# Twelve expert weight buffers and two result buffers in a hybrid attention and expert layer, with weight loads in whole rows and the x tiles loaded later

**Trace summary.** One profiled execution on the slowest core, in us unless ns is written; L12 is line 12 of the kernel. 1 busy time (PEld: TensorE's weight loads), 2 busy tenths in 40 slices (PEclk: granted clock), 3 DMA queues, 4 the chain that ended last, 5 costly groups with the idle time before them and its releaser, 6 DMA issues. The chain is left out here.

```text
span 1021.5 us, 15664 instructions; the slowest of 8 cores (988.3 to 1021.5 us)
## 1 busy us (share of the span) xinstructions
PE 722.6 (71%) x5100; PEld 424.7 (42%) x5100; DVE 535.8 (52%) x1042; ACT 372.5 (36%) x694; POOL 350.8 (34%) x341
## 2 busy tenths in 40 slices
PE   0368899999999979999564337774877657586300
PEld 0234444445555534446342125553555445354200
DVE  0247856548888886445345534552544435453353
ACT  0365533236767622445354122221222212122072
POOL 5000000015555410111404537744555557543300
PEclk9999999999999989999878658987888879787755
DMA  9995799589999867889998447999999998997299
GB/s 178 217 250 99 124 156 172 107 109 109 109 134 127 97 115 234 167 217 162 163 272 177 151 160 149 190 189 207 199 181 200 203 212 164 189 182 146 31 313 346
DMA packets 61620, 176.41 MB, mean 173 GB/s; under 512 B 15319, under 2 KB 15831, under 8 KB 57056
## 3 DMA queue, kind: packets, MB, share of 16 engines
q0 software_dynamic: 34864, 102.51, 64.5%
q1 hardware_dynamic: 24464, 68.46, 20.9%
q10 hardware_dynamic: 2208, 4.38, 1.4%
HBM read 223.64 MB, written 76.05 MB: 293 GB/s over the span
## 5 line engine op out<-in xcount | busy, mean ns | idle before, releaser
L397 PE MATMUL ps<-s_B 128*128 128x512 bf16 (+1 forms) x968 | 210.3, 367 | 1.1 <-DVE s_B L1021 0.9
L1444 POOL DMA_INDIRECT acc_rows<-s_B,s_slst x64 | 102.0, 1594 | 132.9 <-DVE s_B L1267 123.4
L684 PE MATMUL ps<-s_B 128*128 128x256 bf16 x1088 | 129.9, 280 | 5.7 <-issue 3.4
L397 PEld LDWEIGHTS ps<-s_B 128*128 128x128 bf16 x968 | 90.8, 98 | 97.9 <-issue 10.5
L684 PEld LDWEIGHTS ps<-s_B 128*128 128x128 bf16 x1088 | 108.2, 100 | 32.6 <-issue 15.4
L894 ACT ACTIVATE s_B<-ps,s_B,s_A 128x256 bf16<-128x256 bf16 x136 | 65.7, 564 | 150.8 <-PE ps L670 129.1
L670 PE MATMUL ps<-s_identb,s_B 128*128 128x128 bf16 x544 | 46.7, 252 | 98.2 <-DMA s_B<-h_rows,s_slst 95.5
L817 ACT ACTIVATE s_B<-ps 128x512 bf16<-128x512 f32 (+1 forms) x184 | 84.4, 536 | 70.5 <-PE ps L538 70.5
L1242 DVE TENSOR_SCALAR s_B<-ps,s_A,s_B 128x256 bf16<-128x256 bf16 x136 | 46.5, 406 | 106.7 <-PE ps L670 104.7
L699 PE MATMUL ps<-s_B 128*128 128x512 bf16 x272 | 83.3, 461 | 16.6 <-DVE s_B L1250 16.3
L1365 POOL TENSOR_TENSOR s_B<-s_B,s_m 128x512 bf16<-128x512 bf16 x60 | 67.9, 1150 | 70.9 <-ACT s_B L817 70.9
(11 more groups left out here) (181 smaller groups left out, 973.9 us busy)
## 6 DMA issues: line engine op xcount, KB each, us to landing
s_B<-wmoe POOLq DMA_DIRECT2D x28, 768.0 KB, 27.4
w_cast<-wmoe POOLq DMA_DIRECT2D x12, 1536.0 KB, 21.3
s_B<-w_cast SPq DMA_DIRECT2D x11, 1536.0 KB, 26.0
s_B<-x SPq DMA_DIRECT2D x27, 512.0 KB, 12.5
s_B<-wada POOLq DMA_DIRECT2D x12, 1024.0 KB, 24.3
s_B<-wmoe POOLq DMA_DIRECT2D x6, 1536.0 KB, 22.4
s_B<-win POOLq DMA_DIRECT2D x8, 1024.0 KB, 13.3
acc_rows<-s_B SPq DMA_DIRECT2D x16, 512.0 KB, 12.4
```

The lines of the kernel that those rows point to most:

```text
L397: ins = e.matmul(out, lhsT=w[:, k, c0:c0 + n], rhs=x(k), start=k == 0, stop=k == 7)
L684: ins = e.matmul(ps[UB[q]][:, j * 256:(j + 1) * 256], lhsT=wup_v(b)[:, k, c0:c0 + 128], rhs=xgT[s % 2][:, k, :], start=k == 0, stop=k == 7)
L1444: e.indirect_dma_start(out=acc_d, out_offset=bass.IndirectOffsetOnAxis(ap=idx_col(SEQ[p], h)[0], axis=0), in_=yb[p % NY][h], in_offset=Non ...
```

**Starting point.**

- times, us: 1032.1, 1056.94, 1024.1 (median 1032.1)
- profiled execution: 1023.08 us, span 1021.5 us on core 3; cores 988.3 to 1021.5 us
- PE, PEld busy: 722.6 us (71%), 424.7 us (42%)
- DVE, ACT, POOL busy: 535.8 us (52%), 372.5 us (36%), 350.8 us (34%)
- DMA queue q0 (GpSimd's, software): 34864 packets, 102.51 MB, 64.5% of 16 engines
- DMA queue q1 (hardware): 24464 packets, 68.46 MB, 20.9% of 16 engines
- stages of core 3: front to about 80 us, gate behind attention from about 383 us, first expert transposes at 601.6 us, last scatter issued at 959.9 us, final norm to 1021.5 us

**Task.**

```python
def rmsnorm(x, g):
    xf = x.astype(jnp.float32)
    return (xf * lax.rsqrt(jnp.mean(xf * xf, axis=-1, keepdims=True) + NORM_EPS)).astype(x.dtype) * g

def token_mixer_latent(h, k_ctx, v_ctx, cos, sin, w_in, w_conv, b_conv, w_a, w_b, sink, w_o):
    b, cg, xin, q, k, v, ga, gb = split_in(h @ w_in)
    ya = short_conv_branch(b, cg, xin, w_conv, b_conv, w_a)
    # q, k rotated; each query block of 128 reads 3 blocks of keys and all context keys
    yb = window_attention(apply_rope(q), apply_rope(k), v, k_ctx, v_ctx, sink) @ w_b
    return (jax.nn.sigmoid(ga) * ya + jax.nn.sigmoid(gb) * yb) @ w_o

def hierarchical_moe(h, w_group, b_group, w_router, b_router, w_up, w_down):
    # top-1 of 4 groups, top-2 of its 8 experts; combine: (tokens, 32) gate weights
    ...
    for e in range(N_EXPERTS):
        a, u = jnp.split(t @ w_up[e], 2, axis=-1)
        y = y + combine[:, e:e + 1] * ((jax.nn.silu(a) * u) @ w_down[e])
    return y.reshape(shp)

def reference(...):                         # D_MODEL 1024, SEQ 2048, BATCH 8, 32 experts of width 256
    sh1, sc1, g1, sh2, sc2, g2 = jnp.split(silu(c) @ w_ada + b_ada, 6, axis=-1)
    hc = modulate(rmsnorm(ctx, norm1_g), csh1, csc1)        # shift and scale of c_ctx
    k_ctx, v_ctx = context_kv(hc, w_in)
    h = modulate(rmsnorm(x, norm1_g), sh1, sc1)
    x = x + g1 * token_mixer_latent(h, k_ctx, v_ctx, ...)
    h = modulate(rmsnorm(x, norm2_g), sh2, sc2)
    x = x + g2 * hierarchical_moe(h, ...)
    return rmsnorm(x, final_g)
```

**Change tried.**

- Twelve `wx` buffers instead of ten. The two new ones are in two parts (`SPLIT`), the up and the down weights in different places: 0 to 4 and 4 to 6 of six units of 1024 elements.
- The set of direct experts is another one, still twenty: 11, 14 and 19 are in, 13, 15 and 20 are out. Experts 10 and 11 are loaded before the expert stage.
- In the expert stage a direct expert is loaded in one transfer of whole rows (two for the split buffers), one step after its buffer comes free, where it was two transfers of half rows at two steps.
- The two conversions in the gate move ahead, one into the rope stage and one into attention.
- Two pairs of result buffers instead of three. `FG`, the final gain, lies elsewhere and is loaded behind `v_ov`.
- x tiles 4 to 7 wait for the last modulation weights, 8 to 13 for the query weights, all on SyncE's queue; ScalarE loads none.

```diff
@@ -127,10 +127,10 @@
         d_pc = [sem("d_pc%d" % i) for i in range(8)]
         d_xw = [sem("d_xw%d" % i) for i in range(6)]
         d_hr = [sem("d_hr%d" % i) for i in range(4)]
-        d_wx = [sem("d_wx%d" % i) for i in range(10)]
-        d_wb = [sem("d_wb%d" % i) for i in range(10)]
+        d_wx = [sem("d_wx%d" % i) for i in range(12)]
+        d_wb = [sem("d_wb%d" % i) for i in range(12)]
         d_xg = [sem("d_xg%d" % i) for i in range(3)]
-        d_yb = [sem("d_yb%d" % i) for i in range(3)]
+        d_yb = [sem("d_yb%d" % i) for i in range(2)]
         p_md, p_tr, p_rp, p_rot, p_kv, p_cx, p_b, p_sc, p_gl, p_yl, p_pv = [
             sem("p_" + n) for n in ("md", "tr", "rp", "rot", "kv", "cx", "b", "sc", "gl", "yl", "pv")]
         p_gb, p_wo, p_n2, p_lg, p_pf, p_xt, p_up, p_dn = [sem("p_" + n) for n in ("gb", "wo", "n2", "lg", "pf", "xt", "up", "dn")]
@@ -148,17 +148,20 @@
         def expert_of(s):
             return (s % 4) * 8 + s // 4
 
-        DIRECT = (0, 1, 2, 3, 4, 5, 10, 12, 13, 15, 16, 18, 20, 21, 23, 24, 26, 28, 29, 31)
+        DIRECT = (0, 1, 2, 3, 4, 5, 10, 11, 12, 14, 16, 18, 19, 21, 23, 24, 26, 28, 29, 31)
         PRE = [s for s in range(NE) if s not in DIRECT]
         assert len(PRE) == NPC
         SEQ = list(range(NE)) + list(range(NE, NE + NST))
         NS = NE + NST
-        NPIECE_W = 2
-        NB = 10
+        NB = 12
+        SPLIT = (10, 11)
         BF = [s in PRE for s in SEQ]
 
+        def wparts(b):
+            return ((0, 4), (4, 6)) if b in SPLIT else ((0, 6),)
+
         def wx_ready(p):
-            n = sum((NPIECE_W if 5 < SEQ[q] < NE and not BF[q] else 1) for q in range(p % NB, p + 1, NB) if BF[q] == BF[p])
+            n = sum(len(wparts(p % NB)) for q in range(p % NB, p + 1, NB) if BF[q] == BF[p])
             return (d_wb if BF[p] else d_wx)[p % NB], 16 * n
 
         def w8(i):
@@ -328,8 +331,6 @@
                         yield "tr", row
                         router.append(row)
                     row = sq = t
-                if i in (12, 21):
-                    yield "pc", i
                 if i in DX_AT:
                     yield "dx", DX_AT[i]
             yield "early", 0
@@ -349,22 +350,35 @@
             yield "m2e", 6
             yield "m2e", 7
 
-        O_WX = [O_E, O_KV, O_HT, O_HT + 12288, O_MT, O_MT + 12288, O_HT + 24576, O_WS, O_MD + 4096, O_PB]
+        O_WX = [O_E, O_KV, O_HT, O_HT + 12288, O_MT, O_MT + 12288, O_HT + 24576, O_WS, O_MD + 4096, O_PB, O_QO, O_QO + 8192]
+        O_WD = [O_WS + 12288 if b == 10 else O_UC + 12288 if b == 11 else o + 8192 for b, o in enumerate(O_WX)]
         assert NB == len(O_WX)
-        wx = [rg(o, 6144) for o in O_WX]
 
         def wup_v(s):
-            return wx[s][:, 0:4096].rearrange("p (k n) -> p k n", n=512)
+            return rg(O_WX[s], 4096).rearrange("p (k n) -> p k n", n=512)
 
         def wdn_v(s):
-            return wx[s][:, 4096:6144].rearrange("p (f n) -> p f n", n=1024)
+            return rg(O_WD[s], 2048).rearrange("p (f n) -> p f n", n=1024)
+
+        def wx(b, a0, a1):
+            return rg(O_WD[b], 2048) if (a0, a1) == (4, 6) else rg(O_WX[b], (a1 - a0) * 1024)
+
+        def w_f32(x, a0, a1):
+            return wmoe_d[expert_of(x) * 128:expert_of(x) * 128 + 128, a0 * 1024:a1 * 1024]
+
+        def w_conv(x, a0, a1):
+            r0 = expert_of(x) * 768
+            return wc16_d[r0:r0 + 768, 0:1024].rearrange("(p a) n -> p a n", a=6)[:, a0:a1, :]
+
+        def wxa(b, a0, a1):
+            return wx(b, a0, a1).rearrange("p (a n) -> p a n", n=1024)
 
         NG = 3
         xg = [[rg(O_UC + (2 * i + h) * 2048, 1024) for h in range(2)] for i in range(NG)]
         xgT = [rg(O_MT + 24576 + i * 4096, 2048).rearrange("p (k n) -> p k n", n=256) for i in range(2)]
-        yb = [[rg(o + h * 4096, 1024, F32) for h in range(2)] for o in (O_WS + 16384, O_QO + 8192, O_CS)]
+        yb = [[rg(o + h * 4096, 1024, F32) for h in range(2)] for o in (O_WS + 16384, O_CS)]
         NY = len(yb)
-        FG = rg(O_QO, 1024, F32)
+        FG = rg(O_TM + 6144, 1024, F32)
         TB = (0, 1); UB = (2, 3); DB = (4, 5, 6, 7)
         LOADS_AT = {}
         for j in range(NB, NS):
@@ -372,14 +386,10 @@
                 LOADS_AT.setdefault((j - NB) * 28 // (NS - 1 - NB), []).append(j)
         OV_AT = {24: (32,), 27: (33,)}
         assert SEQ[32] == NE and SEQ[33] == NE + 1
-        PIECES_AT = {}
+        F32_AT = {}
         for j in range(NB, NS):
             if SEQ[j] not in PRE and SEQ[j] < NE:
-                for i in range(NPIECE_W):
-                    s0 = j - NB + 1 + i
-                    while s0 in PIECES_AT:
-                        s0 += 1
-                    PIECES_AT.setdefault(s0, []).append((j, i))
+                F32_AT.setdefault(j - NB + 1, []).append(j)
 
         def idx_col(s, h):
             if s < NE:
@@ -714,12 +724,6 @@
             e.dma_start(out=cst[:], in_=cs_d).then_inc(d_cs, 16)
             e.wait_ge(d_cc, 16)
             e.activation(out=scb[:, :, :].rearrange("p k s -> p (k s)"), in_=ccs[:], func=AF.Silu).then_inc(a_scb, 1)
-            def x_load(t):
-                e.dma_start(out=xs[t], in_=x_d[t * 128:(t + 1) * 128, :]).then_inc(d_x[t // 2], 16)
-
-            e.wait_ge(d_ws[2], 16)
-            x_load(5)
-            x_load(7)
 
             def stats(g, h):
                 for t in GT[g][2 * h:2 * h + 2]:
@@ -747,9 +751,6 @@
             e.wait_ge(v_pre, 1)
             stats(0, 0)
             stats(0, 1)
-            e.wait_ge(d_ms, 16)
-            for t in (9, 11, 13):
-                x_load(t)
             e.wait_ge(v_pre, 2)
             modulated(0, 0)
             modulated(0, 1)
@@ -866,9 +867,8 @@
                     e.wait_ge(p_gb, 2 * NGU)
                     for p in (8,):
                         i = PRE.index(SEQ[p])
-                        r0 = expert_of(SEQ[p]) * 768
                         e.wait_ge(d_pc[i % 8], 16 * (i // 8 + 1))
-                        e.dma_start(out=wx[p].rearrange("p (a n) -> p a n", a=6), in_=wc16_d[r0:r0 + 768, 0:1024].rearrange("(p a) n -> p a n", a=6)).then_inc(d_wb[p], 16)
+                        e.dma_start(out=wxa(p, 0, 6), in_=w_conv(SEQ[p], 0, 6)).then_inc(d_wb[p], 16)
                 elif what == "rt" and arg[1] == 1:
                     q = arg[0]
                     gsh = f_gsh[:, 0:CHK[q][1], :]
@@ -1254,7 +1254,7 @@
                     e.wait_ge(d_lst, 16)
                     for i in range(2):
                         e.wait_ge(d_xw[i], XW_ALL[i])
-                if s == 2:
+                if s == 1:
                     for i in range(NH):
                         e.wait_ge(d_hr[i], 64)
                 if SEQ[s] == NE:
@@ -1302,8 +1302,8 @@
                 done[0] = min(done[0] + n, NPC)
 
             def direct(p):
-                r0 = expert_of(p) * 128
-                e.dma_start(out=wx[p], in_=wmoe_d[r0:r0 + 128, :]).then_inc(d_wx[p], 16)
+                for a0, a1 in wparts(p):
+                    e.dma_start(out=wx(p, a0, a1), in_=w_f32(p, a0, a1)).then_inc(d_wx[p], 16)
 
             def win_load(i, w):
                 e.dma_start(out=WSr[i], in_=win_d[w * 128:(w + 1) * 128, :]).then_inc(d_ws[i], 16)
@@ -1332,7 +1332,9 @@
             e.wait_ge(p_rp, 7)
             win_load(2, W_CX1)
             m2_load(0)
-            e.wait_ge(p_rp, 12)
+            e.wait_ge(p_rp, 11)
+            precast(1)
+            e.wait_ge(p_rp, 16)
             precast(1)
             e.wait_ge(p_rp, 20)
             win_load(0, W_B)
@@ -1373,7 +1375,7 @@
                 if i == 16:
                     e.wait_ge(p_gl, 16)
                     win_load(3, W_GB0)
-                if i in (1, 4, 7, 10, 13, 17, 20, 23):
+                if i in (1, 4, 7, 10, 13, 17, 20, 23, 26):
                     precast(1)
             e.wait_ge(p_yl, 32)
             win_load(1, W_GB1)
@@ -1381,9 +1383,7 @@
             direct(1)
 
             for what, arg in behind_gate():
-                if what == "pc":
-                    precast(1)
-                elif what == "dx":
+                if what == "dx":
                     if arg == 2:
                         e.wait_ge(p_gb, 32)
                     elif arg == 3:
@@ -1403,11 +1403,15 @@
                     e.wait_ge(p_gb, 2 * NGU)
                     m2_load(6)
                     m2_load(7)
+                    e.wait_ge(d_xw[4], xw_done(10))
+                    e.wait_ge(d_xw[5], xw_done(11))
+                    direct(10)
                 elif what == "row" and arg == 15:
                     e.wait_ge(p_wo, 32)
                     for i in range(NG):
                         for h in range(2):
                             e.memset(xg[i][h], 0.0).then_inc(g_z, 1)
+                    direct(11)
                 elif what == "rt" and arg[1] >= 8:
                     q, k = arg[0], arg[1] - 8
                     t0, n = CHK[q]
@@ -1463,13 +1467,13 @@
                 for j in OV_AT.get(s, ()):
                     x = SEQ[j]
```

(23 more changed lines are left out.)

**Effect.** Change in run time: +0.67%.

The kernel after takes 1034.58 us (median of 20 runs, 1029.02 to 1096.84) against 1029.4 us (median of 20) for the kernel before: a ratio of 1.0067, 95% interval 1.0044 to 1.0090. That is slower by 0.7%, about 7 us. Runs in which one half of the chip was disturbed are in these two medians but left out of all ratios, and two profiled executions of experiments, disturbed on cores 4 to 7, are read on cores 0 to 3 alone.

A forecast was written before the change was run, and what follows sets the result against it. It took the software DMA queue to bound the expert stage, with gathers behind weight loads. Terms -26 +6 +3 +5 -2 -4 = -18 us took 1032 to 1014 us, range 994 to 1033.

The forecast's parts named there:

- -26, +3 and +5: Expert stage: 12 instead of 14 direct loads, up to 26 us off; lumps delaying gathers 3 us; two result buffers 5 us.
- The start: Before the expert stage: two early loads nearly fit free DMA time, but last dispatch writes stand behind the second; +6 us.
- 23 us of room: Free DMA time from 560 to 610 us, read from a DMA share of 0.53, where the two early loads nearly fit.
- Fewer loads in the stage: Expert stage: 12 instead of 14 direct loads at 13 us each, converted loads staying at eight; up to -26 us.
- loads in one lump: Expert stage: loads issued by step 20 and not 23, in lumps of 1.5 MB that delay gathers; +3 us.
- a load's engine time, 13 us: Price of one 1.5 MB expert load, from 8.6 us per MB moved by the queue between 240 and 385 us.
- Two result pairs instead of three: Expert stage: VectorE needs the scatter of two steps ago, while the queue stays fed; +5 us.
- The wait that the forecast looked for: Expert stage: VectorE waiting for the scatter of two steps ago, some 21 us back, where a half load lands in 27.4 us.
- Two conversions out of the gate: Gate: 26 us of DMA leave a stretch with share 1.0; PE's 14.6 us of row transpose waits shrink by 2 us.
- x tiles behind the query weights: Front: x tiles out of the way of modulation weights, for which PE waits 37.6 us; gives 4 us.
- The wait that the forecast wanted to shorten: Front: PE's wait for modulation weights, 37.6 us, to shrink by 4 us.

**Why the prediction was wrong.**

The forecast was 18 us faster; the kernel is 0.7% slower (ratio 1.0067, interval 1.0044 to 1.0090), about 7 us. **The main cause is the late start of the expert stage.** The loads of experts 10 and 11 were put on GpSimd's DMA queue ahead of the last dispatch writes. These small writes fill the slot list in DRAM, which says which token rows each expert takes; ScalarE's queue loads it when they have landed, and the first gathers wait for that. With these two loads moved behind the first three gathers and nothing else changed, the ratio fell to 1.0000 (0.9966 to 1.0034). With two transfers of the same size added at the same two places to the kernel before, it rose to 1.0194 (1.0121 to 1.0268). Why these two cost more than the two loads is not known; they write to DRAM and not to SBUF.

That the gain of 18 us did not come has a second cause of about the same size: the stage was forecast 18 us shorter (-26, +3 and +5) and came out 5.3 us shorter. The late start accounts for 11 us of the miss, the stage for 13 us, and what lies ahead for about 6 us.

The hops from write to scatter, in microseconds, each the difference between medians of the 8 cores, or of cores 0 to 3 where the row says so:

| | last dispatch write issued | to list load | to first gather | to first scatter | stage |
|---|---|---|---|---|---|
| before | 580.7 | 5.3 | 4.5 | 17.8 | 345.1 |
| after | 580.8 | 14.2 | 9.6 | 21.1 | 339.8 |
| after, two loads behind the gathers | 581.4 | 6.9 | 4.7 | 18.0 | 341.9 |
| before, two more transfers ahead | 577.2 | 27.1 | 9.3 | 18.2 | 345.6 |
| after, cores 0 to 3 | 578.9 | 16.1 | 9.6 | 21.6 | 342.1 |
| after, expert 11 loaded in the stage, three result pairs, cores 0 to 3 | 576.9 | 2.9 | 9.6 | 23.0 | 347.6 |

The first hop as the median of the cores' own values is 5.5, 13.2, 5.6 and 24.5 us in the first four rows. The last row has only the load of expert 10 ahead of the last writes: the first hop is short again, and the two behind it stay long. Moving the load of expert 11 alone, with nothing else changed, was not tried.

Point by point:

1. **The start: forecast +6 us, measured +17.4 us.** This step failed in its size. It named the right wait (the last dispatch writes stand behind the second load) but took its price from capacity: the DMA engines were 47% idle from 560 to 610 us, 23 us of room for 26 us of loads. The order of the transfers counts as well: in the same stretch ran the chain of dispatch writes, list load and gathers, in which each link waits for the one before. On core 3, the DMA view of 560 to 600 us, before and then after:

```profile
q1 hardware_dynamic: 2959, 6.36, 46.5%
q0 software_dynamic: 682, 0.12, 2.5%
...
s_B<-w_cast SPq DMA_DIRECT2D x3, 1536.0 KB, 10.8
...
s_slst<-slot_list ACTq DMA_DIRECT2D x1, 64.0 KB, 2.4
```

```profile
q0 software_dynamic: 1198, 2.50, 50.1%
q1 hardware_dynamic: 2059, 4.32, 40.5%
...
s_B<-w_cast SPq DMA_DIRECT2D x3, 1536.0 KB, 23.8
...
s_slst<-slot_list ACTq DMA_DIRECT2D x1, 64.0 KB, 8.3
```

   GpSimd's queue went from 2.5% of the engines to 50.1%, and a converted expert lands in 23.8 us instead of 10.8, the 64 KB of the slot list in 8.3 us instead of 2.4. The trace shows the list's writers and loader in the kernel before and then after, with first and last issue:

```profile
L1417 POOL DMA_INDIRECT slot_list<-s_pay,s_posi x32: 967/972/1122, 491.3 to 588.5; - x32
L885 ACTq DMA_DIRECT2D s_slst<-slot_list x1: 402/402/402, 594.2 to 594.2; - x1
```

```profile
L1421 POOL DMA_INDIRECT slot_list<-s_pay,s_posi x32: 966/972/1117, 498.7 to 577.8; - x32
L885 ACTq DMA_DIRECT2D s_slst<-slot_list x1: 402/402/402, 594.8 to 594.8; - x1
```

   From the last write to the list load it is 5.7 us before (588.5 to 594.2) and 17.0 us after (577.8 to 594.8). On this core the dispatch writes were issued 10.7 us earlier, and all of it was lost again. The two early loads themselves are not what the list load met: in the trace they land at 572.6 and 590.3 us, and it is issued at 594.8 us. It ran beside SyncE's loads of converted experts, which had been pushed back: the last of them lands at 607.7 us, and at 595.1 us in the kernel before. On the 8 cores the list load took 7.5 to 10.1 us after the change and 1.9 to 4.5 us before. So of the 17.4 us, 8.9 us are writes that land late, and 8.4 us are the two hops behind them. The Trainium skill, "DMA: Bandwidth & Descriptors", sections "Two DMAs through the same engine are not ordered" and "Queues, rings and completion order", says that descriptors of one queue start in order on a DMA engine, and that an engine takes turns between queues packet by packet. The trace agrees with the first: the writes behind the loads in the same queue are waited for 17.0 us and not 5.7. It agrees with the second in that the list load, beside another busy queue, took 8.3 us and not 2.4, and landed (603.2 us) before the last of the large loads; that the turns go packet by packet no run here shows.

2. **Fewer loads in the stage: forecast -26 us, and +3 us for loads in one lump; measured -5.3 us for the stage, with all else that changed in it.** The traffic did fall: the DMA share times the length of the stage went from 321 to 303 us of 16 engines (medians of the 8 cores), 18 us and not 26. The step that failed was to take a load's engine time, 13 us, for its price on the path. Time from one step's scatter to the next one's, in order, medians of the 8 cores:

```
before  12.2  7.1  7.1  7.1  7.0 11.7 11.1 10.5 12.1 14.5  8.8 12.4  9.9  8.8  8.2 13.2  8.4
         8.8  9.0 13.7 10.8 12.7  8.1  8.4 12.1 13.1 17.6  8.1  7.9 11.6  7.8  8.5  6.9
after   12.2  6.5 10.9  6.5 16.3  7.7 17.9  8.2 14.8 12.8  6.7 16.5  7.1 15.1 14.6  6.5 11.1
         7.1 15.3 14.6  7.8 13.5  6.4  7.7  6.7 14.3  7.7  6.8  8.2  6.4  6.7  7.9  6.8
```

   Without a load of GpSimd's queue a step takes about 7.0 us. Count the values from 0: after the change the long ones are 2, 4, 6, 8, 9, 11, 13, 14, 16, 18, 19, 21 and 25, each one behind a step at which a whole expert is loaded (1, 3, 5, 7, 8, 10, 12, 13, 15, 17, 18, 20, and 24 for an overflow expert). What a stage has above 33 steps of 7.0 us, less the 5.2 us that the first value has above 7.0 in both kernels, is 109 us before, for 16 loads (14 and two overflow experts): 6.8 us each. After, it is 104 us for 14 loads, 7.4 us each. By this estimate, which puts the whole excess down to these loads, two loads fewer were worth 14 us and not 26, and 14 loads at 0.6 us more each took 8 us back. The forecast also misread how the loads had lain: before, the code issues one half load at each of the steps 1 to 28, and not up to 23; after, whole loads are packed into steps 1 to 20. With half loads again and all else as after the change, the stage was 4.0 us shorter; the ratios, 1.0033 (0.9999 to 1.0067) and 1.0067, do not part clearly, so that the lump is what makes a load dearer is likely and not shown. With the loads spread over 26 steps the long steps moved with them (up to 19 us), and on four cores the stage was 7.4 us shorter, which is not clear of zero in the time either.

3. **Two result pairs instead of three: forecast +5 us, measured nothing that can be told from zero, nor from 5 us.** Two pairs alone in the kernel before gave 1.0034 (0.9987 to 1.0080), about -1 to +8 us, with a stage of 341.9 us against 345.1 in the one execution that was profiled, the shortest of ten. The wait that the forecast looked for is there: 133.1 us on core 3 after the change, 157.8 us (median) in the kernel with two pairs alone. It stands beside another wait. One step of the kernel after shows this:

```profile
722.75 2.73 DVE L1267 SCALAR_TENSOR_TENSOR s_B<-ps,s_slst,s_B 128x512 f32<-128x512 f32 x4 [9.63 <-DMA acc_rows<-s_B,s_slst]
...
724.24 1.86 PE L680 MATMUL ps<-s_identb,s_B 128*128 128x128 bf16 x16 [6.76 <-DMA s_B<-h_rows,s_slst]
```

   VectorE sat idle 9.63 us until the scatter landed, and PE 6.76 us until its gathered rows did, within 2 us of each other: both the scatter and the gather were issued behind the same weight load in one queue (at 707.5 us). With the third pair back (and eleven expert buffers) VectorE's wait was gone, and the stage was no shorter: 347.6 us on four cores against 342.1, with one load more in it. So VectorE's waits for scatters, 158 us with two pairs alone, cost at most some 8 us of time, the upper end of that interval.

4. **Two conversions out of the gate: forecast -2 us, measured -7 us there and +7 us ahead of it.** From the first gate matmul to the last dispatch write it is 208.5 us before and 201.6 us after. But attention begins 7.0 us later, behind the stretch in which one of the two conversions now stands ahead of modulation and projection weights in the same queue (this was read from the trace and not tried alone). What remains is about 0 and not -2. The stretch from 150 to 200 us (microseconds, then busy time of PE, PEld, DVE, ACT and POOL, PEclk, DMA share, GB/s), before and then after:

```profile
150.00:200.00 50.00, 49.05 (x341) 23.81 (x340) 29.89 (x49) 16.78 (x24) 3.17 (x6) 1.00 0.88 153
```

```profile
150.00:200.00 50.00, 45.73 (x289) 21.44 (x288) 26.45 (x40) 16.80 (x24) 3.17 (x6) 0.97 0.96 162
```

   PE is busy 45.73 us instead of 49.05, at a DMA share of 0.96 instead of 0.88. PE's timeline has one wait for modulation weights (line 407) that was not there, and a slower group of matmuls right behind it; the same group before, and then after:

```profile
162.63 10.52 PE L397 MATMUL ps<-s_B 128*128 128x512 bf16 x48
```

```profile
165.79 0.94 PE L407 MATMUL ps<-s_scb,s_B 128*128 128x2 bf16 x32 [3.32 <-DMA s_B<-wada]
166.59 12.21 PE L407 MATMUL ps<-s_B 128*128 128x512 bf16 x48
```

   The wait is 3.3 us, and the 48 matmuls behind it took 1.7 us more, with a granted clock of 0.89 from 165 to 180 us and 1.00 before the wait. Together they are 5.0 of the 5.6 us by which attention begins later on this core.

5. **x tiles behind the query weights: forecast -4 us, measured 0.** PE's timeline before, and then after:

```profile
59.42 1.81 PE L446 MATMUL ps<-s_B 128*128 128x512 bf16 x4 [4.89 <-DMA s_B<-win]
...
76.48 1.80 PE L446 MATMUL ps<-s_B 128*128 128x512 bf16 x4 [1.46 <-DVE s_B L948]
```

```profile
50.72 1.02 PE L456 MATMUL ps<-s_B 128*128 128x512 bf16 x4 [1.32 <-DMA s_B<-win]
...
73.30 1.86 PE L432 MATMUL ps<-s_identb,s_B 128*128 128x128 bf16 x16 [8.33 <-ACT s_B L748]
...
76.52 1.87 PE L456 MATMUL ps<-s_B 128*128 128x512 bf16 x4 [1.36 <-DVE s_B L948]
```

   The first query matmuls come 8.7 us earlier (50.72 for 59.42 us), but the transposes of the next four x tiles then wait 8.33 us (line 432), because their tiles were loaded later. The next matmuls start at 76.52 us, before the change at 76.48 us. The wait that the forecast wanted to shorten did not shorten: PE waits for modulation weights 40.6 us in all, 3.3 us of it the wait of point 4, where it waited 37.6 us.

The sum: +17.4 us for the start, -5.3 us for the stage, and about 0 for all that lies ahead. This makes some 12 us; the spans differ by 9.3 us in these two executions (medians don't add exactly), and the times by about 7 us in 20 runs each, as the profiled execution of the kernel before lay under its median (1023.08 us for 1029.4).

**What to carry to other kernels.**

Idle DMA time in front of a stage is not free when a chain of small dependent transfers runs in it. Before a large load is moved there, ask which small transfer is issued behind it on the same queue, and put the load behind the last link of that chain: here this order alone was worth 0.7%. A wait that a change brings is not its cost (with two result pairs alone VectorE waited 158 us, and the time grew by 0.8% at the most); look whether another engine waits for the same thing at the same time.

**What the runs showed of the hardware.**

From the issue of the last dispatch write, 128 short rows on GpSimd's queue, to the issue of the load that waits for it, 5.5 us pass with nothing large ahead of it in that queue, 13.2 us with two loads of 1.5 MB ahead, and 24.5 us with two conversions of 1.5 MB from DRAM to DRAM ahead (medians of the 8 cores' own values). A load of 64 KB on ScalarE's queue took 8.3 us while three loads of 1.5 MB of SyncE's queue ran, and 2.4 us where these had nearly landed (core 3, after and before). A load of 1.5 MB with a conversion to bf16, 13 us of engine time by the forecast's estimate, lengthens an expert step by about 7 us and not by 13 (an estimate from the step times), and the long step moves with the load.
